# A shorter software pipeline in two attention stages: two steps fewer, three probability buffers instead of four

### Which function is being tuned?

```python
def memory_cross_attention(q, k, v):
    logits = jnp.einsum('bshd,bmhd->bhsm', q, k).astype(jnp.float32) * ATTN_SCALE
    probs = jax.nn.softmax(logits, axis=-1).astype(v.dtype)
    out = jnp.einsum('bhsm,bmhd->bshd', probs, v)
    return out.reshape(q.shape[0], q.shape[1], -1)
...
        mem_out = memory_cross_attention(q_mem.reshape(bsz, seq, MEM_HEADS, HEAD_DIM), mem_k, mem_v)
        mix = jnp.einsum('bse,ed->bsd', jnp.concatenate([main, mem_out], axis=-1), w_o[layer])
        x = layer_norm(DEEPNORM_ALPHA * x + mix, ln1_g[layer], ln1_b[layer])
```

### What was edited?

The loop has two steps fewer. Transposes, values and turn of an item come at steps i - 2, i - 3 and i - 5 instead of i - 3, i - 5 and i - 7. The list of probability buffers has three entries instead of four, so an exponential waits for the transposes of item i - 3 instead of i - 4. The same instructions are issued on the same data; their order on each engine and the waits differ.

```diff
@@ class Pairs
-        def __init__(self, name, units, o, o3):
+        def __init__(self, name, units, o):
...
-            self.prob = [at(o + 512 * j, 512) for j in range(3)] + [at(o3, 512)]
+            self.prob = [at(o + 512 * j, 512) for j in range(3)]
@@ pe_pairs
-        for i in range(N + 8):
+        for i in range(N + 6):
...
-            if 0 <= i - 3 < N:
-                nj = H.get(i - 3)[3]
-                pb = H.prob[(i - 3) % 4]
-                ps = B.take(q, nm, "pt", i - 3)
-                q.wait_ge(("exp", nm, i - 3))
+            if 0 <= i - 2 < N:
+                nj = H.get(i - 2)[3]
+                pb = H.prob[(i - 2) % 3]
+                ps = B.take(q, nm, "pt", i - 2)
+                q.wait_ge(("exp", nm, i - 2))
...
-            if 0 <= i - 5 < N:
-                u, qt, par, nj = H.get(i - 5)
-                pt = H.turn[(i - 5) % 3]
-                ps = B.take(q, nm, "o", i - 5)
-                q.wait_ge(("pt", nm, i - 5), *u["tv"])
+            if 0 <= i - 3 < N:
+                u, qt, par, nj = H.get(i - 3)
+                pt = H.turn[(i - 3) % 3]
+                ps = B.take(q, nm, "o", i - 3)
+                q.wait_ge(("pt", nm, i - 3), *u["tv"])
...
-            if 0 <= i - 7 < N and (i - 7) % 2:
-                n = (i - 7) // 2
+            if 0 <= i - 5 < N and (i - 5) % 2:
+                n = (i - 5) // 2
                 ps = B.take(q, nm, "ot", n)
-                q.wait_ge(("rows", nm, i - 7), ("rows", nm, i - 8))
+                q.wait_ge(("rows", nm, i - 5), ("rows", nm, i - 6))
@@ act_pairs
-                ps, pb = B(nm, "qk", i), H.prob[i % 4]
+                ps, pb = B(nm, "qk", i), H.prob[i % 3]
                 q.wait_ge(("top", nm, i))
-                if i >= 4:
-                    q.wait_ge(("ps", nm, "pt", i - 4))
+                if i >= 3:
+                    q.wait_ge(("ps", nm, "pt", i - 3))
...
-            if 0 <= i - 3 < N:
-                n = 2 * H.get(i - 3)[3] * P
-                q.wait_ge(("ps", nm, "pt", i - 3))
-                if i - 3 >= 3:
-                    q.wait_ge(("ps", nm, "o", i - 6))
+            if 0 <= i - 2 < N:
+                n = 2 * H.get(i - 2)[3] * P
+                q.wait_ge(("ps", nm, "pt", i - 2))
+                if i - 2 >= 3:
+                    q.wait_ge(("ps", nm, "o", i - 5))
@@ dve_pairs: division of item i - 4 instead of i - 6, low part of the turn of i - 5 instead of i - 7
...
```

More of the change, by code:

```diff
@@ L2396, in pe_pairs @@
                             t.then_inc(*q.did(("ps", nm, "qk", i + y)))
-            if 0 <= i - 3 < N:
-                nj = H.get(i - 3)[3]
-                pb = H.prob[(i - 3) % 4]
-                ps = B.take(q, nm, "pt", i - 3)
-                q.wait_ge(("exp", nm, i - 3))
+            if 0 <= i - 2 < N:
[3 more added lines that the diff above has]
+                q.wait_ge(("exp", nm, i - 2))
                 for x in range(2 * nj):
                     t = q.e.transpose(ps[:, x * P:(x + 1) * P], pb[:, x * P:(x + 1) * P], ident)
-                t.then_inc(*q.did(("ps", nm, "pt", i - 3)))
-            if 0 <= i - 5 < N:
-                u, qt, par, nj = H.get(i - 5)
-                pt = H.turn[(i - 5) % 3]
-                ps = B.take(q, nm, "o", i - 5)
-                q.wait_ge(("pt", nm, i - 5), *u["tv"])
+                t.then_inc(*q.did(("ps", nm, "pt", i - 2)))
+            if 0 <= i - 3 < N:
[3 more added lines that the diff above has]
+                q.wait_ge(("pt", nm, i - 3), *u["tv"])
                 for e in range(2):
@@ L2413, in pe_pairs @@
                         t = q.e.matmul(ps[:, 65 * e:65 * e + 65], pt[:, x * P:(x + 1) * P], u["v"](j, 2 * e + par), start=(j == 0), stop=(j == nj - 1))
-                t.then_inc(*q.did(("ps", nm, "o", i - 5)))
-            if 0 <= i - 7 < N and (i - 7) % 2:
-                n = (i - 7) // 2
+                t.then_inc(*q.did(("ps", nm, "o", i - 3)))
+            if 0 <= i - 5 < N and (i - 5) % 2:
+                n = (i - 5) // 2
                 ps = B.take(q, nm, "ot", n)
-                q.wait_ge(("rows", nm, i - 7), ("rows", nm, i - 8))
+                q.wait_ge(("rows", nm, i - 5), ("rows", nm, i - 6))
                 for e in range(2):
@@ L2436, in act_pairs @@
                 B.drop((nm, "qk", i), ("exp", nm, i))
-            if 0 <= i - 3 < N:
-                n = 2 * H.get(i - 3)[3] * P
-                q.wait_ge(("ps", nm, "pt", i - 3))
-                if i - 3 >= 3:
-                    q.wait_ge(("ps", nm, "o", i - 6))
[L2442 to L2446, removed]
+            if 0 <= i - 2 < N:
[3 more added lines that the diff above has]
+                    q.wait_ge(("ps", nm, "o", i - 5))
+                q.e.copy(H.turn[(i - 2) % 3][:, 0:n], B(nm, "pt", i - 2)[:, 0:n]).then_inc(*q.did(("pt", nm, i - 2)))
+                B.drop((nm, "pt", i - 2), ("pt", nm, i - 2))
+            if 0 <= i - 5 < N and (i - 5) % 2:
+                u, qt = H.get(i - 5)[0:2]
+                n, k = (i - 5) // 2, u["k2"]
                 act_split(q, mix2.hi[:, k:k + 2, qt * P:(qt + 1) * P], B(nm, "ot", n)[:, 0:SEQ].rearrange("p (e t) -> p e t", e=2), ("ps", nm, "ot", n), ("ohi", nm, n))
@@ L2463, in dve_pairs @@
                 q.e.tensor_reduce(H.top[i % 4], ps, AX, ALU.max, negate=True).then_inc(*q.did(("top", nm, i)))
[L2464 to L2467, removed]
+            if 0 <= i - 4 < N:
+                par = H.get(i - 4)[2]
+                n = (i - 4) // 2
+                ps = B(nm, "o", i - 4)[:, 0:130].rearrange("p (e d) -> p e d", e=2)
                 rs = H.share[i % 2]
-                q.wait_ge(("ps", nm, "o", i - 6))
-                q.e.reciprocal(rs, ps[:, :, 64:65]).then_inc(*q.did(("share", nm, i - 6)))
-                q.wait_ge(("share", nm, i - 6))
+                q.wait_ge(("ps", nm, "o", i - 4))
+                q.e.reciprocal(rs, ps[:, :, 64:65]).then_inc(*q.did(("share", nm, i - 4)))
+                q.wait_ge(("share", nm, i - 4))
                 if n >= 2:
                     q.wait_ge(("ps", nm, "ot", n - 2))
[L2474 to L2478, removed]
+                q.e.tensor_tensor(H.rows[n % 2][:, :, 64 * par:64 * par + 64], ps[:, :, 0:64], rs.to_broadcast([P, 2, 64]), ALU.mult).then_inc(*q.did(("rows", nm, i - 4)))
+                B.drop((nm, "o", i - 4), ("rows", nm, i - 4))
+            if 0 <= i - 5 < N and (i - 5) % 2:
+                u, qt = H.get(i - 5)[0:2]
+                n, k, part = (i - 5) // 2, u["k2"], slice(qt * P, (qt + 1) * P)
                 dve_split(q, mix2.hi[:, k:k + 2, part], mix2.lo[:, k:k + 2, part], B(nm, "ot", n)[:, 0:SEQ].rearrange("p (e t) -> p e t", e=2), ("ohi", nm, n), ("mix2", nm, k, qt))
@@ L2496, in memory_pairs @@
                      t=lambda e: [("raw", ("qm", layer), e), (("mk", layer), e)], tv=[("mv", layer, 0), ("mv", layer, 1), ("mv1",)])]
-    mem0 = Pairs("mem0", memory_pairs(0), 17452, 10752)
+    mem0 = Pairs("mem0", memory_pairs(0), 17452)
     def x3(k):
@@ L2641, in emit @@
         dict(q=qx[:, k:k + 2, :], k=kx[:, k:k + 2, :], v=lambda j, h, k=k: vx4[:, j, 2 * k + h, :], causal=True, k2=k,
-             t=lambda e, k=k: [("roped", "qx", k + e), ("roped", "kx", k + e)], tv=[("vx", k), ("vx", k + 1), ("vx1",)]) for k in (0, 2, 4)], 16672, 20268)
+             t=lambda e, k=k: [("roped", "qx", k + e), ("roped", "kx", k + e)], tv=[("vx", k), ("vx", k + 1), ("vx1",)]) for k in (0, 2, 4)], 16672)
     def xb0(k):
```

### What does the profiler show before the change?

The page is one execution under the profiler, slowest core; times in us unless marked ns, Lnnn a source line. Parts: engine busy times, 40 slices in busy tenths (PEclk is TensorE's granted clock), DMA queues, the critical chain, the costliest instruction groups (busy, mean ns, idle before and its releaser), DMA issues.

```text
span 1856.1 us, 26880 instructions
## 1 busy us (share of the span) xinstructions
PE 1810.2 (98%) x11464; PEld 1625.4 (88%) x11464; DVE 1398.7 (75%) x1636; ACT 1077.5 (58%) x1197; POOL 126.5 (7%) x139
## 2 busy tenths in 40 slices
PE   9999999999999999999998999999999999999997
PEld 8999988999998898998897888888888888888885
DVE  6796387567665477655676699898989898889887
ACT  7653344545554354544345577777777677777674
POOL 2353152000000100000010000000000000000000
PEclk9999989999999999999999899999999999999998
DMA  8332233565655464665552399989998999899993
GB/s 286 108 103 69 91 91 115 170 204 157 195 182 184 156 205 137 205 205 176 186 172 102 114 341 374 371 311 377 354 377 308 380 349 379 315 373 369 358 370 139
DMA packets 258983, 438.91 MB, mean 236 GB/s; under 512 B 10309, under 2 KB 131736, under 8 KB 258728
## 3 DMA queue, kind: packets, MB, share of 16 engines
q1 hardware_dynamic: 258856, 437.11, 67.3%
HBM read 436.04 MB, written 1.05 MB: 235 GB/s over the span
## 4 chain that ended last, share of the span: by engine, by line
PE 86%; DVE 4%; ACT 2%; issue 0%; POOL 0%; DVEq 0%; ACTq 0%; POOLq 0%
PE bank L436 25%; PE bank L438 25%; PE bank L437 25%; PE bank L3110 1%; DVE ring_r L426 1%; PE bank L1790 1%; PE bank L2413 1%; PE bank L3027 1%; ACT hi_ring L411 1%; PE bank L1336 1%; PE bank L1328 1%; PE bank L3234 0%; DVE arena L1586 0%; PE bank L3235 0%; PE bank L1341 0%
## 5 line engine op out<-in xcount | busy, mean ns | idle before, releaser
L426 DVE TENSOR_TENSOR ring_r<-ring,hi_ring 128x2048 fp32r<-128x2048 f32 x403 | 910.4, 2286 | 254.5 <-ACT hi_ring L411 254.4
L411 ACT CAST hi_ring<-ring 128x2048 fp32r<-128x2048 f32 x406 | 761.4, 1903 | 149.8 <-PE bank L438 145.8
L436 PE MATMUL bank<-hi_ring,arena_r 128*128 128x512 f32 (+1 forms) x1542 | 574.7, 373 | 0.7 <-DVE ring_r L426 0.7
L437 PE MATMUL bank<-ring_r,arena_r 128*128 128x512 f32 (+2 forms) x1550 | 572.9, 370 | 0.0
L438 PE MATMUL bank<-hi_ring,arena_r 128*128 128x512 f32 (+1 forms) x1542 | 571.3, 370 | 0.0
L436 PE MATMUL bank<-ring_r,hi_ring 128*128 128x256 f32 (+1 forms) x1400 | 401.7, 287 | 6.0 <-DVE ring_r L426 2.7
L438 PE MATMUL bank<-ring_r 128*128 128x256 f32 (+1 forms) x1400 | 396.8, 283 | 0.0
L437 PE MATMUL bank<-ring_r,hi_ring 128*128 128x256 f32 (+1 forms) x1400 | 396.7, 283 | 0.0
L436 PEld LDWEIGHTS bank<-hi_ring,arena_r 128*128 128x128 f32 x1542 | 290.5, 188 | 52.8 <-DVE ring_r L426 2.4
L437 PEld LDWEIGHTS bank<-ring_r,arena_r 128*128 128x128 f32 (+1 forms) x1550 | 291.6, 188 | 50.9
L438 PEld LDWEIGHTS bank<-hi_ring,arena_r 128*128 128x128 f32 x1542 | 290.4, 188 | 50.9
(11 more groups left out here) (413 smaller groups left out, 1634.8 us busy)
## 6 DMA issues: line engine op xcount, KB each, us to landing
ring<-in_w_gu_moe SPq DMA_DIRECT2D x176, 1024.0 KB, 6.4
ring<-in_w_down_moe SPq DMA_DIRECT2D x88, 1024.0 KB, 5.3
ring<-in_w_in SPq DMA_DIRECT2D x31, 1024.0 KB, 5.4
ring<-in_w_gu_dense SPq DMA_DIRECT2D x22, 1024.0 KB, 5.2
ring<-in_w_up SPq DMA_DIRECT2D x16, 1024.0 KB, 5.4
ring<-in_w_down SPq DMA_DIRECT2D x16, 1024.0 KB, 5.0
ring<-in_w_in_a SPq DMA_DIRECT2D x10, 1024.0 KB, 5.4
ring<-in_w_down_dense SPq DMA_DIRECT2D x10, 1024.0 KB, 5.0
```

The lines of the kernel that those rows point to most:

```text
L411: q.e.copy(hi_ring[:, b:b + m], ring[:, a:a + m]).then_inc(*q.did(("hi", of.tag, i)))
L426: q.e.tensor_tensor(ring_r[:, a:a + m], ring[:, a:a + m], hi_ring[:, b:b + m].bitcast(F32), ALU.subtract).then_inc(*q.did(("lo", of.tag, i)))
L436: q.e.matmul(ps, a[0], b[0], start=first, stop=False)
L437: q.e.matmul(ps, a[0], b[1], start=False, stop=False)
```

### What were the times without the change?

| | |
|---|---|
| median of 3 runs | 1855.88 us (1854.85 to 1858.08) |
| profiled execution | 1858.08 us, span 1856.1 us |
| mean granted TensorE clock | 0.987 |
| TensorE busy | 1810.2 us, 98% |
| VectorE busy | 1398.7 us, 75% |
| ScalarE busy | 1077.5 us, 58% |
| TensorE's share of the chain that ended last | 86% |

### Did it help?

Slower: a run takes 0.67% more time than it did.

The changed kernel takes 1865.47 us (median of 5 runs, 1863.75 to 1868.95) beside 1854.85 us for the kernel before in the same runs: a ratio of 1.0067, with a 95% interval of 1.0049 to 1.0086. It is slower. The time lies above the range of the prediction, 1851.5 to 1861.5 us. The profiled execution took 1863.94 us, with a span of 1862.0 us.

What follows compares the result with a forecast made beforehand. In layer 1's attention TensorE, ScalarE and VectorE wait for each other in turn; in layer 0's stretch TensorE is always busy. -2.5 + 1.5 + 1.0 + 1.0 = +1.0 us gives 1856.8 us, range 1851.5 to 1861.5.

Steps and rivals of the forecast that it cites:

- drain: Last eight steps of layer 1's attention loop, 8.5 us: two steps dropped, only waits and little TensorE work vanish, gain 2.5 us.
- start: Start of layer 1's attention: first value matmul, ahead of the third pair's scores, waits for a third exponential, loss 1.0 us.
- shorter lead of the transposes: Layer 1's attention: the scores' lead hardly matters, since eight banks already make each transpose wait for the newest exponential.
- layer 0's attention: First layer's four items between linear matmuls: two steps run in one burst, loss of 1.0 us once.
- The mechanism: Attention loop: a value matmul needs a copy ScalarE makes one step earlier, behind that step's exponentials; chain 2.25 us.
- the granted clock: Layer 1's attention stage: the clock may fall at other moments, moving the stage by some microseconds either way.
- five pairs: Layer 1's attention: 2.25 us chain against roughly 1.9 us of TensorE work, loss 0.3 us per pair, 1.5 us.
- The rival that the waits hide and the tail runs at full clock: Layer 1: waits hide behind other queues, full-clock tail takes 4.5 of its 8.5 us, 1851.4 us; faster 0.27.

### Why was the prediction wrong?

It forecast 1856.8 us (1855.88 and 1.0 make 1856.9), about no change, as the sum of a gain of 2.5 us in the drain (the last steps of layer 1's attention loop, which has two steps fewer) and losses of 1.5 us in the loop's middle, 1.0 us at its start and 1.0 us in layer 0. The measured kernel took 1865.47 us against 1854.85, ratio 1.0067.

**The main cause** is that the value matmuls follow the transposes by one step instead of two. Between the two lies a copy on ScalarE, in the queue behind the exponentials of the newest item, and those need the newest scores. TensorE runs out of other work before the copy is done. With the values put back to two steps behind the transposes (division and turn behind them, and two more steps), and the shorter lead of the transposes and the three probability buffers kept, the kernel took 1851.36 us against 1856.12 for the kernel before, ratio 0.9982 (0.9965 to 1.0). With the opposite, transposes and four buffers as before and the values one step behind, it stayed slow though values, division and turn stood at the same steps as in the fast kernel, ratio 1.003 (1.0012 to 1.0048); there the loss shows in layer 0's attention, 27.62 us against 22.25, and not in the length of layer 1's stage, 39.06 us against 40.31 at a higher clock.

**The mechanism was named; three terms failed in size.** The prediction said that a copy behind the exponentials would be waited for, and it was. But the drain's gain did not come, layer 0's waits are twice the size forecast, and the granted clock, which was let move "either way", was lower. In the layer-1 stage (from the last rotation matmul to the output projection) the terms can be read between the starts of the score matmuls. TensorE's idle time, a stretch's length less its busy time, tells the waits apart from work that only moved from one stretch to another. The old order has two profiles (the kernel before, and the change in layer 0 alone), the new order three (the whole change twice, and the change in layer 1 alone); in the row on layer 0 the two single changes trade places.

| Term | Predicted | Idle, old order | Idle, new order | Change in idle time | Change in length |
|---|---|---|---|---|---|
| start: first to third group of scores | +1.0 us | 1.28, 1.28 us | 2.00, 2.00, 2.00 us | +0.7 us | +2.4 us |
| five pairs: third to last group of scores | +1.5 us | 2.74, 2.74 us | 4.08, 4.10, 4.08 us | +1.3 to +1.4 us | +2.9 to +4.0 us |
| drain: last scores to output projection | -2.5 us | 3.03, 3.02 us | 2.41, 3.88, 3.86 us | -0.6 to +0.9 us | -0.1 to -1.5 us |
| layer 0's attention | +1.0 us | 0, 0 us | 2.03, 2.01, 2.01 us | +2.0 us | +2.5 us |

Start, five pairs and drain, of the kernel before and of the second profile of the whole change (length, busy time and count of TensorE, weight load, VectorE, ScalarE and GpSimd, then granted clock, DMA share, GB/s):

```profile
985.02:988.89 3.87, 2.59 (x22) 1.89 (x21) 3.86 (x8) 2.41 (x6) 1.14 (x2) 1.00 0.90 302
988.89:1008.62 19.73, 16.99 (x139) 14.87 (x138) 12.97 (x38) 12.73 (x36) 0.00 (x0) 0.94 0.42 155
1008.62:1024.37 15.75, 12.72 (x80) 11.47 (x79) 7.40 (x27) 6.35 (x16) 0.00 (x0) 0.72 0.01 2
```

```profile
985.60:991.91 6.31, 4.31 (x33) 3.26 (x33) 4.14 (x8) 4.85 (x11) 1.13 (x2) 1.00 0.96 333
991.91:1014.71 22.80, 18.70 (x146) 16.09 (x145) 14.08 (x44) 11.38 (x33) 0.00 (x0) 0.93 0.25 93
1014.71:1028.95 14.24, 10.36 (x61) 9.10 (x61) 6.02 (x20) 5.32 (x14) 0.00 (x0) 0.71 0.01 2
```

The lengths add up to 6.3 to 8.8 us, where the prediction had +1.0. The idle times add up to about 5 us with the second profile of the whole change.

- *The drain.* This term missed by most. It has two steps fewer, but what it lost is work, which now stands ahead of the last scores (61 matmuls are left in it of 80, and start and middle are longer for it), and not waits. One wait of 1.50 us for an exponential is gone. In two of the three profiles value matmuls wait about 0.7 and 1.8 us for copies instead, and all three end on the old wait of 1.3 us for the last division. The first profile of the whole change has less idle time, 2.41 us, but ran its whole drain at a granted clock of 0.50 and was no shorter. The prediction also began the last eight steps at the turn at 1015.52 us; their first matmul starts at 1012.36.
- *The five pairs.* The waits came out near the forecast, in part by luck. It set a chain of 2.25 us (a reduce, two exponentials, a copy) against 1.9 us of TensorE work, 0.3 us for each pair. The two durations that it names for that work, 0.66 and 1.10 us, give 1.76 us at most, and the chain lacks the mask, 0.43 us, which stands ahead of the reduce in every causal item. In one turn in the first profile, mask, reduce, exponentials and a copy of half size take from 997.65 to 999.94 us, TensorE's other work ends at 999.27, and the values wait 0.72 us. Three pairs have such a wait (0.24, 0.72 and 0.34 us); the other two wait 1.36 us each for exponentials.
- *The start.* The first value matmuls wait 0.64 us, less than the 1.0 us forecast. The rest of the 2.4 us is mostly work that moved ahead of the third group of scores, four transposes and eight value matmuls.
- *Layer 0.* The prediction expected one wait of 1.0 us; there are two, 1.15 and 0.89 us, since two steps run in one burst and in both the second and the third burst a value matmul stands before its copy is done. (The profile puts the longer wait down to VectorE's reduce, which had ended 0.85 us before; the copy ended 0.1 us before.) TensorE was busy for all of this stretch before, so nothing hides the waits.

**What held.** The shorter lead of the transposes and the fourth buffer do not matter: the kernel with both taken away and the values two steps behind the transposes was no slower than before. The waiting does move through all three engines: in the first profile VectorE's wait for scores grew from 3.4 to 7.4 us and ScalarE's for maxima from 11.0 to 16.2. The rival that the waits hide and the tail runs at full clock did not come about with this change.

**Is it the place in the queue?** Only in part. With the copy moved ahead of the exponentials, layer 1's value matmuls waited for no copy, but ScalarE stood 7.7 us for the transposes, TensorE 5.1 us for the exponentials, the stage took 42.5 us against 40.3 before, and the kernel still took 1862.8 us, ratio 1.0036.

**The clock.** The layer-1 stage ran at a mean granted clock of 0.86 to 0.87 in both profiles of the old order and in two of the three of the new one, so the 3.8 to 4.3 us between those are the order's; 2.9 us of them are idle time. The first profile of the whole change has 0.78 in its 46.29 us: at two levels, 1.2 and 2.4 GHz, that is 2 x 0.22 x 46.29 = 20.4 us at the lower one, against 2 x 0.14 x 40.31 = 11.3 us before.

Much of the timed loss goes with the clock, too. Each run has its mean granted clock on record. The kernel before took 1849.2 to 1849.6 us in four runs at 0.992 and 1858.8 to 1859.1 us in four at 0.987, about 1.9 us for 0.001; a straight line through all of its 19 runs gives 1.6 us. These 19 runs average 1854.4 us at 0.9895, the eight of the whole change beside them 1865.3 us at 0.9859. An estimate from these figures puts about 6 to 7 of the 10.9 us between them to the clock and 4 to 5 to the rest, near the 5 us of idle time. Two profiled executions at the same clock, 0.987, differ by 4.6 us: 1858.08 us before and 1862.67 us with the whole change. With the change in layer 0 alone, 12 runs average 1861.7 us at 0.9859, so by the same estimate 6 to 7 of that kernel's 7.2 us go with the clock.

**What stays open.** Why the clock is lower with the change is not shown. In the profile of the change in layer 0 alone, about 10 us of the work up to layer 1 ran at half clock and that work took 3.9 us longer, with no more idle time than before; the second profile of the whole change has none of it. Both such stretches, near 735 and 930 us, start behind pauses of 1.5 and 0.9 us in and after a layer norm; the kernel before has the same pauses and kept its full clock there. Whether the waits in layer 0 set them off, or only the moment at which those pauses now fall, was not settled.

### What carries over to other kernels?

When a software pipeline is made shorter, count for each stage how far its input's last producer stands behind the newest item in its own engine's queue, and list every instruction of that chain, the mask too: the lag must cover the chain, not just the producer's own duration. Lags of different stages are not worth the same: here the transposes could come a step earlier for free, and the values could not. A drain with fewer steps saves only the waits that vanish from it; work that moves ahead of it is paid there. And when a change alters where an engine pauses, compare the granted clock of many runs before calling the whole difference waiting.

### What did the runs show of the hardware?

TensorE's granted clock fell in a stage where it paused often and for little, 0.2 to 1.8 us at a time: in the old order 0.78 between 1004 and 1008 us and 0.56 between 1016 and 1020 us. The Trainium skill, "TensorE: Matmul & The Clock Gate", section "A second HAM failure mode: psum-queue depth-cycling", tells of a kernel whose groups of matmuls are parted by short pauses so often that the clock swings between its two levels. This stage agrees, with mean clocks of 0.78 to 0.96 in eight profiles. Not expected was how much it varies with one and the same order: 0.78 and 0.87 for the whole change, and with the change in layer 0 alone a stretch at half clock near 737 us that the whole change does not have there in its second profile. The kernel with the change in layer 0 alone ranged over 14.8 us (1851.9 to 1866.74), so one run says little of a change of a few microseconds here.
